# Float32 matmuls on halves and quarters of TensorE's columns instead of split operands, and scores by row pairs inside the V projection

## The chip, the cores and the metric

The kernel runs on the 8 NeuronCores of one Trainium2 chip. Each core computes 64 of the 512 tokens and needs nothing from the others. The metric is device time in microseconds (us) of the slowest core. The engines are TensorE (PE in the rows; PEld are its weight loads), VectorE (DVE), ScalarE (ACT), GpSimd (POOL) and SyncE (SP), which here only issues DMAs.

## The reference

One decoder layer on x of shape (1, 512, 1024) in float32, with native sparse attention (NSA) as its mixer:

```python
x = x + nsa_mixer(rmsnorm(x, attn_norm)); x = x + conv_glu_mlp(rmsnorm(x, mlp_norm)); out = rmsnorm(x, final_norm)
# mixer: q (16 heads of 64), kc vc ks vs kw vw (4 kv heads of 64), 48 gates = h @ w_in
# compressed: blocks of 32 tokens, stride 16 -> gelu(blk @ w1) @ w2, softmax of q against 31 blocks
# selected, window: softmax(q k / 8 - slope * distance), causal (all blocks and all 512 tokens are in reach here)
# o = sigmoid(g0) * o_cmp + sigmoid(g1) * o_sel + sigmoid(g2) * o_win;  o @ w_out
# mlp: u = h @ w_up (1024 x 5632); causal convolution of 3 taps over tokens; (silu(g) * a) @ w_down (2816 x 1024)
```

## The kernel before

A core owns 64 tokens and also carries the 2 tokens ahead of them (the halo, for the convolution): 66 rows (`Q`). Keys and values are computed for all 512 tokens of its window.

All weights are 102 tiles of 128 x 1024 float32 (512 KB), loaded by SP in the order of use into a ring of 9 slots, and of 17 once the memory of the normalized input (`hT_h`, `hT_l`) is free, which is after the V projection. A tile that comes next to a slot waits until the old one is used (`slot_of`, and the waits of the SP block).

Precision comes from a split: `x = high + low`, both in the format fp32r, and a product is three fp32r matmuls, high x high, low x high and high x low. ACT makes the high part of each weight tile (`high`, L525), DVE or POOL the low part (`make_low`, L299; one in three on POOL). This is done for 94 of the 102 tiles. The 8 tiles of the compression, the scores, and the products with probabilities are plain float32 matmuls.

The order on each engine is written out by hand, and semaphores join the engines. In order of time:

- Tile by tile the projections for compressed keys and values (`project`, L960 to L962), while DVE makes `hT_l` (L716) and POOL squares the input and adds the squares (L465, L468) for the RMS.
- The query by tokens (`by_tokens`, L969 to L971): 66 rows as the stationary operand, 512 columns of weights moving, 8 tiles.
- Keys of the selected and the window branch; inside the last of the four projections the 9 score units of the selected branch (`score`, L1029; the halo's is L1037), each followed by a mask with bias on DVE (L782), an exponential on ACT and a scaling on POOL.
- The compression (L1056), transposes of the selected branch (L1072), scores of the window branch, then the V projection (L1121) with the transposes of the window branch in its second half.
- Probabilities times values (L1142, one kv head pair of columns per matmul), output projection (8 tiles, `by_tokens` again), residual and second norm.
- The MLP: 11 chunks of 4 up tiles (L1188 to L1190: 66 rows stationary), whose results are copied by ACT, transposed by PE, convolved on POOL (L456) and DVE (L899), passed through SiLU and split again; then 22 down tiles (L1200), and the final norm.

Of the kernel before, what the change touches and what calls it, by code (L numbers as in the profile page):

```python
# [75 lines left out]
SPLIT = [n for n in range(N_END) if not N_W1 <= n < N_V]  # L76

CHUNK = 2
CHUNKS = FT // CHUNK
CW = 2 * CHUNK * P  # L80
CT = 4

AHEAD = 4

WITH_V3 = (UNITS + 3) // 2


RING = 9
SPLIT_RING = 5
LATE = 2 * KT * T * 4 // (D * 4)  # L90
# [38 lines left out]
def low_on_pool(i):  # L129

    return split_index(N_Q) <= i < len(SPLIT) - 3 and i % 3 == 0


def lows(i):

    return sum(low_on_pool(j) == low_on_pool(i) for j in range(i + 1))


def after_v(i, t):

    first = (i - 2) * WITH_V3 + (0, 1, 3, 4)[t]
    return slice(first, first + 1 + t % 2)


def build(nc):
    x_d = nc.dram_tensor("xT", [P, KT, T], F32, kind="ExternalInput").ap()
    xq_d = nc.dram_tensor("x_own", [Q, D], F32, kind="ExternalInput").ap()
# [6 lines left out]
    fg_d = nc.dram_tensor("final_gain", [OWN, D], F32, kind="ExternalInput").ap()  # L154
    out_d = nc.dram_tensor("out", [OWN, D], F32, kind="ExternalOutput").ap()

    with ExitStack() as ctx:
# [24 lines left out]
        wg_h, wg_l = sb("wg_h", [P, KT, GATES], F32R), sb("wg_l", [P, KT, GATES], F32R)  # L182
        x1, hq_h, hq_l = sb("x1", [Q, D]), sb("hq_h", [P, KT, Q], F32R), sb("hq_l", [P, KT, Q], F32R)
        to_rows, to_halo = sb("to_rows", [Q, 2, OWN]), sb("to_halo", [Q, HEADS, HALO])
        rstd = sb("rstd", [P, T])
        sumsq, meansq, rstd_tok = sb("sumsq", [P, TB + 4]), sb("meansq", [P, TB + 4]), sb("rstd_tok", [P, TB + 4])
        half_pow, table_first = sb("half_pow", [P, TB + 4]), sb("table_first", [P, 1])
        u_factor = sb("u_factor", [Q, 1])
# [4 lines left out]
        gate_tok, gates, gates_h = sb("gate_tok", [Q, GATES]), sb("gates", [P, UNITS, 3]), sb("gates_h", [HROWS, HEADS, 3])  # L193
        gel, gel2 = sb("gel", [P, 2, HH, P]), sb("gel2", [P, 2, HH, P])
        bias = sb("bias", [P, 3, T])
        pc, pc_T = sb("pc", [P, UNITS, NC]), sb("pc_T", [NC, GROUPS, GQ])
        mn, mn_c = sb("mn", [P, BRANCHES, UNITS]), sb("mn_c", [P, UNITS])
        sums, rs = sb("sums", [P, 3, UNITS]), sb("rs", [P, 3, UNITS])
# [3 lines left out]
        xT, sq = at(off, "xT_s", [P, KT, T]), at(off + KT * T * 4, "sq", [P, 2, T])  # L202
        diag = sq
        prob = at(off, "prob", [P, UNITS, T])
        place[0] = off + (KT + 2) * T * 4
        oT_h, oT_l = at(off, "oT_h", [P, KT, Q], F32R), at(off + size([P, KT, Q]), "oT_l", [P, KT, Q], F32R)
        hT2_h, hT2_l = (at(off + n * size([P, KT, Q]), name, [P, KT, Q], F32R) for n, name in ((2, "hT2_h"), (3, "hT2_l")))
        result, sq1 = at(off + 4 * size([P, KT, Q]), "result", [OWN, D]), at(off + 4 * size([P, KT, Q]) + D * 4, "sq1", [Q, D])
        assert 4 * size([P, KT, Q]) + 2 * D * 4 <= (KT + 2) * T * 4
# [6 lines left out]
        q_tok = at(off + 2 * size([P, GROUPS, TP]), "q_tok", [Q, D])  # L216
# [7 lines left out]
        aT = late_sb("aT", [P, FT, 2, OWN], F32R)  # L224
        u_tok, uT = late_sb("u_tok", [Q, 2, CW]), late_sb("uT", [P, 2, 2 * CHUNK, Q])
        conv, th = late_sb("conv", [P, 2, 2 * CHUNK, OWN]), late_sb("th", [P, 2, CHUNK, OWN])
        act_s, y_low, fgain = late_sb("act_s", [P, 2, CHUNK, OWN]), late_sb("y_low", [OWN, D]), late_sb("fgain", [OWN, D])

        wh, wl = sb("wh", [P, SPLIT_RING, D], F32R), sb("wl", [P, SPLIT_RING, D], F32R)
        late = place[0]  # L230
# [15 lines left out]
        pool_low, blk_done, bias_done, p_scaled = sem("pool_low"), sem("blk_done"), sem("bias_done"), sem("p_scaled")  # L246
        sq_done, sq_added = sem("sq_done"), sem("sq_added")
        x2_sum = sem("x2_sum")
        conv0, u_factor_done = sem("conv0"), sem("u_factor_done")

        hT_h_done, wh_done, hq_high = sem("hT_h_done"), sem("wh_done"), sem("hq_high")
        row_done, wg_high, q_copied, gate_copied = sem("row_done"), sem("wg_high"), sem("q_copied"), sem("gate_copied")
# [3 lines left out]
        oT_high, x1_squared, hT2_high = sem("oT_high"), sem("x1_squared"), sem("hT2_high")  # L256
        uT_done, a_high, y_copied, x2_squared = sem("uT_done"), sem("a_high"), sem("y_copied"), sem("x2_squared")

        hq_low = sem("hq_low")
        dve_low, hT_done, diag_step, diag_done = sem("dve_low"), sem("hT_done"), sem("diag_step"), sem("diag_done")  # L260
        sumsq_done, wg_done, c2_done, k_done = sem("sumsq_done"), sem("wg_done"), sem("c2_done"), sem("k_done")
# [4 lines left out]
        oT_done, x1_done, hT2_done = sem("oT_done"), sem("x1_done"), sem("hT2_done")  # L266
# [5 lines left out]
        o_first, y_first = sem("out_first_half_ready"), sem("y_first_half_ready")  # L272
        split_used, whole = sem("split_tiles_used"), sem("whole_tiles_used")
        gate_ready, gates_ready, qT_ready = sem("gate_ready"), sem("gates_ready"), sem("qT_ready")
        scores_ready, cmp_ready, tr_ready, o_ready = sem("scores_ready"), sem("cmp_ready"), sem("tr_ready"), sem("o_ready")
        hT2_ready, uT_ready = sem("hT2_ready"), sem("uT_ready")
# [7 lines left out]
        def wait_low(eng, i):  # L284

            eng.wait_ge(pool_low if low_on_pool(i) else dve_low, lows(i))

        def wait_used(eng, n):

            if n in SPLIT:  # L290
                eng.wait_ge(split_used, split_index(n) + 1)
            else:
                eng.wait_ge(whole, n - N_W1 + 1)

        def make_low(eng, engine, i):

            r = i % SPLIT_RING
            eng.wait_ge(wh_done, i + 1)
            engine.tensor_tensor(wl[:, r, :], slots[slot_of(SPLIT[i])[0]][:, :], wh[:, r, :].bitcast(F32), ALU.subtract)\  # L299
                .then_inc(pool_low if low_on_pool(i) else dve_low, 1)  # L300

        def y_wait(eng, h):

            if h == 0:
                eng.wait_ge(y_first, 1)
            else:
                wait_used(eng, N_END - 1)
# [11 lines left out]
        def channel(i, c):  # L319

            return CHUNK * i + c % CHUNK + c // CHUNK * FT

        def slope(unit):
            return tab[rows(unit), C_SLOPE + unit:C_SLOPE + unit + 1]

        def pt_unit(eng, copy, n, done):

            eng.wait_ge(tr_ready, n + 1)
            src = tr[n % 2]
            b, u = divmod(n, UNITS)  # L330
            if b == BRANCHES:
                if u < 2:
                    src, dst = src[0:NC, :].rearrange("p (g c) -> p g c", g=2), pc_T[:, 2 * u:2 * u + 2, 0:R * OWN]
                else:
                    src, dst = src[0:NC, 0:HROWS].rearrange("p (g c) -> p g c", g=GROUPS), pc_T[:, :, R * OWN:GQ]
            elif u < TILES:
                src, dst = src[:, :].rearrange("p (k c) -> p k c", c=P), pt[:, b, :, u // 2, u % 2 * P:u % 2 * P + P]
            else:
                src, dst = src[:, 0:TB * HROWS].rearrange("p (k g c) -> p k g c", k=TB, g=GROUPS), pt[:, b, :, :, R * OWN:GQ]
            copy(dst, src).then_inc(done, 1)  # L340
# [40 lines left out]
        def _(pool):  # L381
# [90 lines left out]
            for n in range(3):  # L472
                bias_unit(n)
# [835 lines left out]
```

## Time and profile before

| what | value |
|---|---|
| median of 3 runs (lowest, highest) | 331.96 us (330.94, 332.64) |
| the profiled execution: time / span of its slowest core | 331.31 us / 328.1 us |
| busy in the span: PE, DVE, POOL, ACT | 82%, 68%, 55%, 47% |
| the eight cores' spans | 325.4 to 328.1 us |
| granted clock of PE, mean of each core | 0.942 to 0.957 |
| chain that ended last, by engine | PE 46%, DVE 24%, POOL 17%, ACT 5% |

The span runs from the first to the last instruction of the slowest core; the device time holds some 3 us more around it. Busy shares are averages over stages with different limits, so the section of rows below begins with a table by stage. In the chain the largest single lines are POOL conv L456 (10%), DVE conv L899 (8%), and the low parts of the split, wl L299 (7% on POOL and 7% on DVE).

### The profile page before, as it was taken

The numbers are of one execution on the slowest core, as the hardware profiler recorded it, in microseconds if no ns is written. First come the engines' busy times: TensorE is split into PE (matmuls) and PEld (weight loads), VectorE is DVE, ScalarE is ACT, GpSimd is POOL, SyncE is SP. The second block draws the span as 40 slices with busy tenths as digits, with TensorE's granted clock in tenths as the row PEclk, the third lists the DMA queues.
The fourth block names the chain that finished last, engine by engine and source line by source line (L and its number), as shares of the span: only waits on it lengthen the run. The fifth ranks groups of instructions, "written<-read, shape, count | busy, mean of one in ns | idle before, by whom it ended". The sixth has DMA issues, their size and how long they took to land.

```text
span 328.1 us, 3522 instructions; the slowest of 8 cores (325.4 to 328.1 us)
## 1 busy us (share of the span) xinstructions
PE 267.9 (82%) x1189; PEld 173.4 (53%) x1189; DVE 224.7 (68%) x320; ACT 155.4 (47%) x255; POOL 180.9 (55%) x166
## 2 busy tenths in 40 slices
PE   0559989999999799979999888875975977659690
PEld 0328746884389637858676444432542543436350
DVE  1699699234324664643113679999999999999983
ACT  3662155632412382215214595655655673656542
POOL 2799448694361071910200579676676769755901
PEclk9999999999999999979999999998979789995896
DMA  6999657720039801100799868975969888660001
GB/s 151 353 329 329 201 137 236 232 71 1 0 79 287 277 1 64 66 0 0 216 325 296 258 232 256 293 235 170 286 225 252 241 267 253 192 203 0 0 0 32
DMA packets 16318, 57.79 MB, mean 176 GB/s; under 512 B 1835, under 2 KB 2347, under 8 KB 16301
## 3 DMA queue, kind: packets, MB, share of 16 engines
q1 hardware_dynamic: 15581, 56.38, 55.9%
q10 hardware_dynamic: 720, 1.20, 1.2%
q8 instruction: 9, 0.15, 0.2%
q14 instruction: 8, 0.07, 0.1%
HBM read 57.30 MB, written 0.26 MB: 175 GB/s over the span
## 4 chain that ended last, share of the span: by engine, by line
PE 46%; DVE 24%; POOL 17%; ACT 5%; issue 4%; DMA 3%; DVEq 0%; POOLq 0%; ACTq 0%; SPq 0%
POOL conv L456 10%; DVE conv L899 8%; POOL wl L299 7%; DVE wl L299 7%; PE bank L1121 6%; PE bank L1029 5%; PE bank L1142 5%; PE bank L1056 4%; PE bank L960 4%; DVE hT_l L716 4%; PE bank L962 3%; PE bank L961 3%; ACT wh L525 3%; DMA xT_s<-xT 3%; PE bank L969 2%
## 5 line engine op out<-in xcount | busy, mean ns | idle before, releaser
L525 ACT ACTIVATE wh<-slot 128x1024 fp32r<-128x1024 f32 x94 | 97.2, 1051 | 42.7 <-PE bank L962 14.0
L299 POOL TENSOR_TENSOR wl<-slot,wh 128x1024 fp32r<-128x1024 f32 x29 | 77.3, 2665 | 62.1 <-ACT wh L525 62.0
L299 DVE TENSOR_TENSOR wl<-slot,wh 128x1024 fp32r<-128x1024 f32 x65 | 97.4, 1514 | 17.6 <-ACT wh L525 17.5
L1188 PE MATMUL bank<-wh,hT_h 128*66 128x512 f32 x88 | 38.0, 432 | 17.0 <-DVE wl L299 11.7
L899 DVE SCALAR_TENSOR_TENSOR conv<-uT,vec,conv 128x64 f32<-128x64 f32 x88 | 44.3, 543 | 4.9 <-POOL conv L456 0.7
L456 POOL TENSOR_SCALAR conv<-uT,vec 128x64 f32<-128x64 f32 x44 | 33.5, 774 | 17.0 <-ACT uT L532 17.0
L960 PE MATMUL bank<-hT_h,wh 128*128 128x512 f32 x64 | 28.2, 440 | 15.4 <-DVE hT_l L716 14.1
L1189 PE MATMUL bank<-wh,hT_l 128*66 128x512 f32 x88 | 37.3, 424 | 0.0
L1190 PE MATMUL bank<-wl,hT_h 128*66 128x512 f32 x88 | 37.0, 421 | 0.0
L1188 PEld LDWEIGHTS bank<-wh,hT_h 128*66 128x66 f32 x88 | 13.0, 148 | 31.0 <-DVE wl L299 14.7
L421 POOL TENSOR_SCALAR bias<-tab 128x512 f32<-128x512 f32 (+1 forms) x18 | 13.3, 744 | 28.6 <-DVE mn L782 28.6
L1200 PE MATMUL bank<-wh,aT 128*128 128x512 f32 x44 | 21.5, 489 | 8.8 <-DVE wl L299 4.7
L960 PEld LDWEIGHTS bank<-hT_h,wh 128*128 128x128 f32 x64 | 12.3, 192 | 27.4 <-issue 17.7
L961 PE MATMUL bank<-hT_h,wl 128*128 128x512 f32 x64 | 25.7, 402 | 0.0
L962 PE MATMUL bank<-hT_l,wh 128*128 128x512 f32 x64 | 25.6, 400 | 0.0
L782 DVE CUSTOM_DVE_ANT_0 prob<-bank,bias 128x512 f32<-128x512 f32 (+1 forms) x18 | 12.4, 690 | 15.0 <-PE bank L1029 12.6
L538 ACT ACTIVATE prob<-prob,mn 128x512 f32<-128x512 f32 (+1 forms) x18 | 13.0, 720 | 16.5 <-DVE mn L782 16.3
L1200 PE MATMUL bank<-wl,aT 128*128 128x512 f32 x44 | 19.5, 443 | 0.0
L1200 PEld LDWEIGHTS bank<-wh,aT 128*128 128x128 f32 x44 | 9.8, 222 | 16.6 <-DVE wl L299 8.9
L446 POOL TENSOR_SCALAR prob<-prob,rs 128x512 f32<-128x512 f32 (+1 forms) x18 | 14.3, 814 | 7.3 <-DVE rs L792 7.3
L1190 PEld LDWEIGHTS bank<-wl,hT_h 128*66 128x66 f32 x88 | 13.0, 148 | 9.3 <-issue 1.9
L1029 PE MATMUL bank<-kT,qT 64*128 64x512 f32 x32 | 16.7, 628 | 0.0
(163 smaller groups left out, 454.2 us busy)
## 6 DMA issues: line engine op xcount, KB each, us to landing
slot<-weights SPq DMA_DIRECT2D x102, 512.0 KB, 5.8
xT_s<-xT SPq DMA_DIRECT2D x4, 512.0 KB, 10.4
tab<-positions ACTq DMA_DIRECT2D x1, 673.5 KB, 9.5
x<-x_own SPq DMA_DIRECT2D x1, 264.0 KB
fgain<-final_gain SPq DMA_DIRECT2D x1, 256.0 KB, 8.4
out<-result SPq DMA_DIRECT2D x2, 128.0 KB, 2.3
wg<-w_gate ACTq DMA_DIRECT2D x1, 192.0 KB, 8.8
w2k<-w_k ACTq DMA_DIRECT2D x1, 128.0 KB, 11.1
```

Source lines behind the costliest of these rows:

```text
L299: engine.tensor_tensor(wl[:, r, :], slots[slot_of(SPLIT[i])[0]][:, :], wh[:, r, :].bitcast(F32), ALU.subtract)\
L456: g_.tensor_scalar(conv[:, i % 2, c, :], uT[:, i % 2, c, HALO:Q], vec[:, V_TAP + 2 * 2 * FT + m:V_TAP + 2 * 2 * FT + m + 1], vec[:, V_CB + ...
L525: a.activation(wh[:, i % SPLIT_RING, :], slots[slot_of(n)[0]][:, :], ACT.Copy).then_inc(wh_done, 1)
L899: v_.scalar_tensor_tensor(conv[:, c % 2, m, :], uT[:, c % 2, m, tap:tap + OWN], gain(V_TAP + tap * 2 * FT + channel(c, m)), conv[:, c % 2, ...
L960: t_.matmul(dst[:, :], wh[:, s, c], hT_h[:, k, :], start=(k == 0), stop=False)
L961: t_.matmul(dst[:, :], wl[:, s, c], hT_h[:, k, :], start=False, stop=False)
L962: m = t_.matmul(dst[:, :], wh[:, s, c], hT_l[:, k, :], start=False, stop=(k == KT - 1))
L1029: m = t_.matmul(dst[:, :], qT[half(g), j:j + 2, :].rearrange("p j t -> p (j t)"), kT[b][half(g), g // 2, :], start=True, stop=True)
L1188: t_.matmul(dst, hT2_h[:, k, :], wh[:, s, cs], start=(k == 0), stop=False)
L1189: t_.matmul(dst, hT2_l[:, k, :], wh[:, s, cs], start=False, stop=False)
L1190: m = t_.matmul(dst, hT2_h[:, k, :], wl[:, s, cs], start=False, stop=(k == KT - 1))
L1200: m = t_.matmul(sc[h][:, :], a_, w_[:, s, 512 * h:512 * h + 512], start=(f == 0 and w_ is wh), stop=(f == FT - 1 and w_ is wl))
```

## The change

Query, output, up and down projections no longer split anything: their tiles are used as plain float32, straight from the slots. To keep the narrow token side from wasting the array, each is cut by columns: the 64 own tokens are a stationary operand of 64 columns that is used twice, once for each half of the weights' columns, with results on PSUM partitions 0 to 63 and 64 to 127; the halo sits in a stationary operand of 32 columns (of which 2 tokens count) that is used four times, for each quarter of the weights' columns, on partitions 0, 32, 64 and 96:

```diff
-            def by_tokens(n, dst, h, high, low, first, last):
-                s = parts(n)
-                cs = slice(512 * h, 512 * h + 512)
-                t_.matmul(dst[0:Q, :], high, wh[:, s, cs], start=first, stop=False)
-                t_.matmul(dst[0:Q, :], low, wh[:, s, cs], start=False, stop=False)
-                return t_.matmul(dst[0:Q, :], high, wl[:, s, cs], start=False, stop=last)
+            def by_tokens(n, own, halo, h, first, last):
+                wait_tile(pe, n)
+                w = slots[slot_of(n)[0]]
+                for z in range(2):
+                    t_.matmul(own[OWN * z:OWN * z + OWN, :], h[:, HALO:Q], w[:, DH * z:DH * z + DH], start=first, stop=last)
+                for q in range(4):
+                    m = t_.matmul(halo[HTOK * q:HTOK * q + HTOK, 0:DQ], h[:, 0:HTOK], w[:, DQ * q:DQ * q + DQ], start=first, stop=last)
+                m.then_inc(whole, 1)
```

So the residual, the second norm and the output also lie on 128 partitions, 64 tokens times two halves of the columns; sums over a row's two halves (four quarters for the halo) are made by small matmuls with the constant matrices `halves` and `quarters`. The up projection has 6 chunks (five of 4 blocks, one of 2) instead of 11; the halo's matmuls of two k come together. The two quarters of the halo are added by DVE after the transposes (`conv_halo`).

```diff
+                for k in range(KT):
+                    n = up_tile(c, k)[0]
+                    wait_tile(pe, n)
+                    for z in range(SIDES):
+                        t_.matmul(bank[c % 2][OWN * z:OWN * z + OWN, 0:w], hT2[:, k, :], side(k, z), start=(k == 0), stop=(k == KT - 1))
+                    if k % 2:
...
+                        for kk in (k - 1, k):
+                            for z in range(SIDES):
+                                r = HTOK * (SIDES * (kk % 2) + z)
+                                m = t_.matmul(bank[2 + c % 2][r:r + HTOK, 0:w], hT2h[:, kk, :], side(kk, z), start=(kk < 2), stop=(kk >= KT - 2))
```

The split stays for 12 tiles (the keys' and values' projections over 512 tokens); all their low parts are now made by DVE, and its ring has 3 places instead of 5. The weight ring has 10 slots, and 14 more after the V projection (24 instead of 17).

Probabilities times values write 64 columns per kv head, the two heads of a pair in turn on the two halves. The squares for the RMS go from POOL to ACT (`ACT.Square`, 8) and DVE (three additions), and POOL no longer runs while DVE makes `hT_l`.

The scores of both branches move into the V projection's first nine steps (a step is one quarter of a tile's contraction for 128 tokens: six fp32r matmuls), two at a time, on the upper and the lower 64 rows of the array; the halo rows of both branches are one unit. The transposes of all units come in the steps after that and behind them:

```diff
+            def scores(i):
...
+                if i:
+                    pe.wait_ge(masked, 2 * i)
+                for e in range(2):
+                    m = t_.matmul(tr[e][:, :], qT[half(e), j:j + 2, :].rearrange("p j t -> p (j t)"), kT[b][half(e), h, :], start=True, stop=True)
+            def with_v(step):
+                if step < SPAIRS:
+                    scores(step)
+                elif step == SPAIRS:
+                    halo_scores()
+                else:
+                    for n in range(2 * (step - SPAIRS - 1), 2 * (step - SPAIRS)):
+                        transposes(n)
```

On PE, inside the last key projection before (`bank3` is its result, `kT0` the selected branch's keys, `bank4` and `bank5` take scores in turn):

```order
L1029 MATMUL bank5<-kT0_72,qT_70 128x512
L960 MATMUL bank3<-hT_h_113,wh_111 128x512
L961 MATMUL bank3<-hT_h_113,wl_112 128x512
L962 MATMUL bank3<-hT_l_114,wh_111 128x512
L1029 MATMUL bank4<-kT0_72,qT_70 128x512
```

and on PE now, one step of the V projection with the pair of scores behind it and the next step's first matmul (`bank6` and `bank7` take the pair, `kT1` is the window branch's keys):

```order
L1071 MATMUL bank3<-wl_114,hT_h_115 128x512
L973 MATMUL bank6<-kT1_73,qT_70 128x512
L973 MATMUL bank7<-kT1_73,qT_70 128x512
L1071 MATMUL bank0<-wh_113,hT_h_115 128x512
L1071 MATMUL bank0<-wh_113,hT_l_116 128x512
```

The scores have left the key projections, and six V matmuls stand between two pairs of them where three matmuls stood between two single ones.

On PE, one tile of the output projection before (`oT_h`, `oT_l` are the split attention output):

```order
L969 MATMUL bank4<-wh_111,oT_h_92 66x512
L970 MATMUL bank4<-wh_111,oT_l_93 66x512
L971 MATMUL bank4<-wl_112,oT_h_92 66x512
L969 MATMUL bank5<-wh_111,oT_h_92 66x512
L970 MATMUL bank5<-wh_111,oT_l_93 66x512
L971 MATMUL bank5<-wl_112,oT_h_92 66x512
```

and now the last two tiles of it, the two transposes of the residual and the first two tiles of the up projection:

```order
L909 MATMUL bank4<-slot4_121,oT_93 64x512 x2
L911 MATMUL bank5<-slot4_121,oT_93 32x256 x4
L909 MATMUL bank4<-slot5_122,oT_93 64x512 x2
L911 MATMUL bank5<-slot5_122,oT_93 32x256 x4
L1103 MATMUL bank6<-ident_49,x1_56 128x128 x4
L1107 MATMUL bank7<-ident_49,x1h_57 128x128 x2
L1138 MATMUL bank0<-slot6_123,hT2_94 64x512 x2
L1138 MATMUL bank0<-slot7_124,hT2_94 64x512 x2
L1145 MATMUL bank2<-slot6_123,hT2h_95 32x512 x2
L1145 MATMUL bank2<-slot7_124,hT2h_95 32x512 x2
```

Six matmuls of 66 rows and 512 columns have become two of 64 rows and 512 columns and four of 32 rows and 256 columns, and in the up projection four and four of 512 columns for two tiles where twelve stood.

## Rows read from the trace of the kernel before

**Rows 1.** Table by stages: stretch, us, busy (count) of PE, PEld, DVE, ACT, POOL; clock, DMA, GB/s

```profile
11.70:43.90 32.20, 27.37 (x101) 19.05 (x101) 29.62 (x23) 12.96 (x17) 25.66 (x17) 1.00 0.80 275
43.90:56.80 12.90, 12.90 (x75) 8.09 (x73) 12.55 (x13) 7.09 (x8) 8.73 (x5) 1.00 0.81 231
56.80:91.90 35.10, 35.10 (x132) 20.96 (x130) 11.75 (x25) 15.23 (x32) 20.40 (x25) 1.00 0.24 73
91.90:106.30 14.40, 14.40 (x130) 14.40 (x130) 5.92 (x14) 3.12 (x5) 6.70 (x10) 1.00 0.69 201
106.30:123.90 17.60, 15.59 (x79) 7.89 (x76) 11.29 (x30) 10.62 (x23) 6.42 (x7) 1.00 0.42 139
123.90:157.30 33.40, 30.39 (x162) 24.50 (x162) 16.18 (x23) 10.78 (x19) 10.59 (x10) 0.95 0.08 30
157.30:174.90 17.60, 17.60 (x73) 13.02 (x73) 1.49 (x6) 1.81 (x7) 2.35 (x1) 1.00 0.97 296
174.90:188.40 13.50, 12.28 (x58) 7.17 (x58) 8.12 (x11) 7.90 (x13) 4.04 (x2) 1.00 0.84 276
188.40:320.60 132.20, 102.28 (x396) 58.33 (x396) 122.87 (x173) 79.67 (x126) 91.27 (x68) 0.91 0.64 193
320.60:328.10 7.50, 0.00 (x0) 0.00 (x0) 2.74 (x4) 1.90 (x5) 0.91 (x3) 0.66 0.15 35
```

**Rows 2.** Groups by line of the MLP stage, 188.4 to 320.6 us

```profile
L299 DVE TENSOR_TENSOR wl<-slot,wh 128x1024 fp32r<-128x1024 f32 x43 | 60.3, 1420 | 1.0 <-ACT wh L525 1.0
L299 POOL TENSOR_TENSOR wl<-slot,wh 128x1024 fp32r<-128x1024 f32 x21 | 57.2, 2722 | 17.0 <-ACT wh L525 16.8
L899 DVE SCALAR_TENSOR_TENSOR conv<-uT,vec,conv 128x64 f32<-128x64 f32 x88 | 44.3, 543 | 4.9 <-POOL conv L456 0.7
L456 POOL TENSOR_SCALAR conv<-uT,vec 128x64 f32<-128x64 f32 x44 | 33.5, 774 | 17.0 <-ACT uT L532 17.0
```

**Rows 3.** Timeline of PE, last key projection to compression: start, us, engine, line

```profile
73.00 0.39 PE L960 MATMUL bank<-hT_h,wh 128*128 128x512 f32 x1
73.68 0.39 PE L960 MATMUL bank<-hT_h,wh 128*128 128x512 f32 x1
...
74.13 0.39 PE L962 MATMUL bank<-hT_l,wh 128*128 128x512 f32 x1
74.45 1.12 PE L1029 MATMUL bank<-kT,qT 64*128 64x512 f32 x2
75.50 0.50 PE L960 MATMUL bank<-hT_h,wh 128*128 128x512 f32 x1
...
76.39 1.12 PE L1029 MATMUL bank<-kT,qT 64*128 64x512 f32 x2
...
90.02 1.90 PE L1037 MATMUL bank<-kT,q_halo 128*32 128x512 f32 x4
91.86 14.56 PE L1056 MATMUL bank<-blk,slot 128*128 128x128 f32 x128
```

**Rows 4.** Timeline of DVE and POOL in the first 46 us

```profile
10.81 11.61 DVE L716 SCALAR_TENSOR_TENSOR hT_l<-xT_s,vec,hT_h 128x512 fp32r<-128x512 f32 x8 [3.01 <-ACT hT_h L549]
...
22.34 4.29 DVE L299 TENSOR_TENSOR wl<-slot,wh 128x1024 fp32r<-128x1024 f32 x2
```

**Rows 5.** Timeline of DVE, later stretches

```profile
43.20 2.35 DVE L299 TENSOR_TENSOR wl<-slot,wh 128x1024 fp32r<-128x1024 f32 x2
...
115.50 0.69 DVE L782 CUSTOM_DVE_ANT_0 prob<-bank,bias 128x512 f32<-128x512 f32 x1 [0.72 <-PE bank L1029]
...
128.16 0.49 DVE L847 TENSOR_TENSOR pc<-bank,tab 128x128 f32<-128x128 f32 x2 [3.53 <-PE bank L1037]
...
132.40 2.76 DVE L299 TENSOR_TENSOR wl<-slot,wh 128x1024 fp32r<-128x1024 f32 x2
```

**Rows 6.** Timeline of PE, transposes of two units in the V projection

```profile
147.59 1.03 PE L1072 MATMUL bank<-ident,prob 128*128 128x128 f32 x8
```

**Rows 7.** Table by stretch, as Rows 1, while DMA was the busiest

```profile
20.00:30.00 10.00, 7.54 (x31) 5.38 (x30) 10.00 (x7) 2.79 (x4) 9.40 (x7) 1.00 0.99 330
```

More of the change, by code:

```diff
@@ L292, in wait_used @@
             else:
[L293 to L307, printed above, removed]
+                eng.wait_ge(whole, WHOLE.index(n) + 1)
         def rows(unit):
@@ L797, in _, with masks @@
-            factors(0)
-            for h in range(PAIRS):
-                keys(1, h)
+            keys(1, 0)
+            lows(i_v + 1)
+            keys(1, 1)
+            lows(i_v + 2)
+            def masks(first, end):
+                for n in range(first, end):
+                    r, i = score_rows(n), 2 * (n // 4) + n % 2
+                    dve.wait_ge(scores_ready, n // 2 + 1)
+                    dve.wait_ge(bias_done, i + 1)
+                    v_.tensor_tensor_reduce(prob[r, n, :], tr[n % 2][r, :], bias[r, i % BIASES, :], 1.0, 10 * MASKED, ALU.add, ALU.min,
+                                            mn[r, n:n + 1]).then_inc(masked, 1)
@@ L887, in _ @@
[L887 to L892 removed]
+            masks(8, 10)
+            factors(0)
+            lows(i_v + 3)
@@ new lines, in _ @@
+                for g in (2 * h, 2 * h + 1):
+                    m = t_.matmul(bank[h][half(g), 0:GQ], vc[:, g * HD:g * HD + HD], pc_T[:, g, :], start=False, stop=True)
+                m.then_inc(o_ready, 1)
+            for j in range(KT):
+                if j % R == 0:
+                    pe.wait_ge(oT_even, 2 * (j // R + 1))
+                    pe.wait_ge(oT_odd, 2 * (j // R + 1))
+                by_tokens(N_OUT + j, sc[0], sc[1], oT[:, j, :], j == 0, j == KT - 1)
+            pe.wait_ge(x1_done, 1)
@@ L1194, in down @@
-            def down(f, h):
-                s = parts(N_DOWN + f)
-                pe.wait_ge(aT_done, f // CHUNK + 1)
-                a_ = aT[:, f, :, :].rearrange("p e t -> p (e t)")
-                for w_ in (wh, wl):
-                    m = t_.matmul(sc[h][:, :], a_, w_[:, s, 512 * h:512 * h + 512], start=(f == 0 and w_ is wh), stop=(f == FT - 1 and w_ is wl))
-                return m
-            last = FT - SPLIT_RING
-            for f in range(last):
-                if f == 1:
-                    channels(CHUNKS - 1)
-                down(f, 0)
-                down(f, 1).then_inc(split_used, 1)
@@ new lines, in _ @@
+            for f in range(FT):
+                if f == 2:
+                    channels(CHUNKS - 1)
+                wait_tile(pe, N_DOWN + f)
+                if f % CHUNK == 0:
+                    pe.wait_ge(act_done, f // CHUNK + 1)
+                for h in range(2):
+                    m = t_.matmul(sc[0][OWN * h:OWN * h + OWN, :], aT[:, f, :], slots[slot_of(N_DOWN + f)[0]][:, 512 * h:512 * h + 512],
+                                  start=(f == 0), stop=(f == FT - 1))
+                m.then_inc(whole, 1)
@@ L1217, in head_order @@
+            pe.wait_ge(x2_squared, 1)
+            t_.matmul(sc[1][:, DQ + 2:DQ + 3], halves[:, :], sumsq[:, TB + 4:TB + 5], start=True, stop=True).then_inc(rows_ready, 1)
 def head_order():
```

956 lines of the change are left out of this document (444 added, 512 removed).

## The prediction

> **What bounds the kernel now.** I read the page's busy shares first (PE 82%, DVE 68%), then a table by stages, since these shares mix stages with different limits. In [rows 1] look at which engine is busy for the whole of a stretch. From 43.9 to 106.3 us it is PE. In the MLP, 188.4 to 320.6, it is DVE: 122.87 of 132.2 us, with PE at 102.28. The groups of that stretch [rows 2] say what DVE does there: 60.3 us are low parts of weight tiles, 44.3 the convolution; POOL spends another 57.2 on low parts. So the MLP pays for the split, not for matmuls. Elsewhere the split is hidden, and PE time is what counts.
>
> Then the timeline of PE for prices [rows 3]. Three fp32r matmuls of 512 columns take 0.68 us, start to start (73.00 to 73.68). A plain float32 matmul of 512 columns stands as two instructions ("x2"): the halo's scores, two matmuls, four instructions, run from 90.02 to 91.86, so 0.46 each, 0.92 a matmul. Plain float32 thus costs four columns' time where the split costs three; the change can win on PE only if matmuls on different columns of the array run at the same time.
>
> **The unknown.** No matmul of this trace writes PSUM partitions from 32, 64 or 96 on, so no row shows two column parts running together. Two bounds: one after the other (every instruction at its 0.46 us), or together. I take together, two instructions at a time. The reason is in the shapes: the 32-column scores in [rows 3] cost no less per instruction than a full array would, so the idle columns bring nothing by themselves, and other weights can stand there. Why two and not four for the quarters: the rows of PE start in program order, and a float32 matmul's second instruction must wait for its first, which uses the same columns. In A A B B C C D D, then, B's first runs beside A's second, C's first beside B's second: two at any time.
>
> The Trainium skill (page "TensorE: Matmul & The Clock Gate", section "Part 3: Packing small matmuls") says that matmuls on different column groups run concurrently and gives 2.38 times for three groups, 0.79 a group. An estimate by it: halves (168 us one after the other) at 1.59, quarters (110) at 3.17, 141 us against my 139, so 302 in the end. No row here shows it, and it alone speaks for four quarters at a time.
>
> **What a switch costs.** Scores use 64 rows of the array between matmuls of 128. From one such score to the next is 1.94 us (74.45 to 76.39); its parts, three fp32r and one float32, are 0.68 + 0.92 = 1.60 [rows 3]. I take the difference, 0.34, for each trip to another cutting of the array and back; halves and quarters make one such trip per query or output tile and one per two up tiles. Both bounds: 0, and 0.34 plus an unpaired instruction at each end of a group.
>
> **Stage by stage**, as difference to [rows 1].
>
> - *Input projection, 32.2 us.* `hT_l` takes 1.45 us each, 11.61 for eight, while POOL squares [rows 4]; a low part, twice as large, takes 2.15 at that time (4.29 for two) and 1.18 when POOL rests (2.35 for two) [rows 5]. POOL now waits, so a `hT_l` should take some 0.75, and the first group ends 6 us earlier, at about 18.6 instead of 24.7. Behind it three groups at 24 x 0.227 = 5.45, ten small sums (1.6, estimate from the 0.11 us per instruction of 14.4 us for 128 in [rows 3]) and one float32 matmul: 37.5 instead of 43.9. **-6.4.** The new ACT squares and DVE additions, about 10 us in a row, are hidden behind groups 1 and 2 with 1 us to spare; without that cover up to 4 come back.
> - *Query, 12.9 us.* A tile: halves 4 x 0.46 / 2 = 0.92, quarters 8 x 0.23 / 2 = 0.92, trip 0.34: 2.18. Eight tiles 17.4, gates 2 (32 short instructions, estimate at half the 0.11 of a 128-column one in [rows 3]): **+6.5**.
> - *Keys, 35.1 us.* Four projections at 5.45 and the transposes 1.1: 22.9. The scores have left: **-12.2**.
> - *Compression, 14.4:* unchanged.
> - *From there to the values, 51.0 us (17.6 + 33.4).* A pair of scores waits for both masks of the pair before it, and all V matmuls behind it on PE wait too. A cycle is a pair 1.05 (74.45 to 75.50 [rows 3]), two masks 1.5 (0.69 each [rows 5], and their read), wake-up 0.1: 2.7, and a V step of 6 x 0.227 = 1.37 fits in it. Eight cycles 21.6. DVE does more between masks: the compressed softmax, 4.2 (128.16 to 132.40 [rows 5]), a low part 1.4, the GELU's tail 1 (estimate): 6.6. Then the halo step 1.37 + 1.84 + 0.2 = 3.4; seven steps with two units of transposes, 1.37 + 0.9 ([rows 6], 1.03 to the modelled end) + 0.1: 16.6; six units left over 3.5; first copies 0.5. Sum 52.2: **+1.2**. ACT's exponentials (0.9 each) and POOL's scalings lie beside it.
> - *Values, 17.6 us.* The same count of instructions, now in pairs: 8.9. **-8.7.**
> - *Output and norm, 13.5 us.* 17.4 + 0.5 + 2.7 (residual 0.7, transposes 0.6, gain 0.7, three wake-ups): 20.6, the 2.7 an estimate from like shapes in [rows 5]. **+7.1.**
> - *MLP, 132.2 us.* Two up tiles: 8 instructions of halves and 8 of quarters at 0.46 in pairs, 3.68, trip 0.34: 4.02. 22 such: 88.4. Transposes of the chunks 5. Down: 22 x 0.92 = 20.2. Sum 113.6: **-18.6.** Gone on DVE are 60.3 us of low parts; it keeps 44.3 of convolution and some 8, in 113 us; POOL keeps 33.5 [rows 2]. These are the covers under which a chunk's convolution costs nothing. What is late next is PE.
> - *End, 7.5 us:* one pass over 128 partitions for two over 64, one more small matmul: -0.1.
>
> Sum -31.2: a span of 328.1 - 31.2 = 296.9; the profiled execution had 331.31 around it, 3.2 more, and lay 0.65 below the median, which is within the runs shown. **300 us.**
>
> *DMA.* 512 KB (0.524 MB) at 330 GB/s [rows 7] is 1.6 us a tile. After the V projection 64 tiles are to be fetched into 24 slots: 102 us, from about 143 to 245. The last down tile is used near 290, so DMA is not the bound; it becomes the bound if PE drops under 1.6 us an up tile (forecast 2.0). On SP's queue tiles no longer wait for a low part, only for their use.
>
> **The rivals.**
>
> 1. *Quarters four at a time, switches free.* Query and output tile 1.38, two up tiles 2.76: 40 us less, 260, close to DMA's floor (245 plus the last tile and the end, 255). For it: the 0.34 is measured on another cutting. Against it: the order A A B B above. 22%.
> 2. *Switches drain the array.* Then the first and the last instruction of each group run alone: +0.92 per two up tiles, +0.69 per query and output tile, 31 us in all: 331, no change at worst, 320 to 330 if partly. For it: the score in [rows 3] starts 0.32 behind the matmul ahead of it (74.13 to 74.45) where 0.23 is usual. Against it: that is a small gap, not a whole instruction. 13%.
> 3. *Column parts share something and overlap badly: slower.* All matmuls on halves and quarters, one after the other, are 59 (query, output) + 162 (up) + 40 (down) + 17 (values) = 278 us; overlapped twofold 139. My gain of 31 is used up when they take 170, an overlap of 1.64. With 1.4 it is 360, with none, and row pairs of scores serial too (+7), 446. For it: nothing in this trace shows an overlap, and the two parts' moving operands have to be read at the same time. Against it: the parts have their own weights and their own PSUM partitions. 20%.
>
> The skill's rule that bears on the second (page "TensorEngine Tiling (Array Packing)", section "Key Properties") is that changing the tiling mode, not just the tile, drains TensorE. By that rule the time would be rival 2's. The trace agrees with some cost, 0.34 us a trip. No run here shows how much of it is draining.
>
> **How the numbers follow.** Forecast, 280 to 318 us, 45%; rival 1 22%; rival 2 13%, of which 3 near no change and 1 above; rival 3 20%. A measurement of this kernel can tell about 0.5%. Faster: 45 + 22 + 9 = 76%; within 0.5%: 3%; slower 21%. The range from 256 (rival 1 with DMA's floor) to 340 (an overlap of 1.55) leaves out most of rival 3 and little below. The likeliest's own range is 280 to 318: an up pair between 3.3 and 4.8 us.
>
> **What would show it.** Start to start of two up tiles: 4.0 forecast, 2.8 rival 1, 4.9 rival 2, over 6 rival 3. Start of the second half's first instruction while the first half's second still runs. `hT_l` at 0.7 to 0.8 us. First query matmul near 37.5 us, compression from about 80 to 94, values about 9 us, MLP about 114 with PE busy nearly throughout and DVE at half. The prediction is wrong if the up tiles wait for DMA, if DVE and not PE ends the V projection's steps by more than 7 us, or if halves run one after the other.

## The result and the profile after

The changed kernel takes 260.83 us (median of 8 runs, 260.2 to 261.43) against 331.92 us: a ratio of 0.7856, 95% interval 0.784 to 0.7873. It is faster by 71 us; 300 was forecast. The profiled execution took 261.13 us with a span of 259.3. In three of the six executions of each of three versions below (half the trips, and the two that group everything) one die shows a granted clock near 0.92 and the time is some 16 us longer; the times and ratios given are those of the others.

The page of the changed kernel: busy time, two rows of the span in 40 slices, and the chain.

```profile
PE 240.1 (93%) x1429; PEld 127.7 (49%) x1429; DVE 99.5 (38%) x248; ACT 68.3 (26%) x131; POOL 56.6 (22%) x111
...
PEclk9999999979999999999999999999999999999997
DMA  6999955996202898020005999999999999999301
...
PE 62%; issue 21%; POOL 7%; DVE 4%; DMA 3%; ACT 1%; POOLq 0%; SPq 0%; DVEq 0%; ACTq 0%
```

DVE went from 68% to 38% and POOL from 55% to 22%; PE is busy nearly everywhere, and DMA from slice 23 on. The table by stages, columns as in [rows 1] (stretch, us, busy of PE, PEld, DVE, ACT, POOL, then clock, DMA share, GB/s):

```profile
38.40:54.60 16.20, 16.20 (x129) 5.47 (x128) 8.69 (x11) 3.65 (x5) 0.00 (x0) 1.00 0.79 228
54.60:79.40 24.80, 24.80 (x108) 20.42 (x107) 8.60 (x10) 9.22 (x15) 13.41 (x16) 0.93 0.39 123
79.40:93.90 14.50, 14.50 (x131) 14.47 (x130) 4.18 (x9) 1.47 (x2) 0.00 (x0) 1.00 0.70 205
93.90:140.40 46.50, 45.56 (x253) 30.35 (x252) 26.30 (x71) 22.83 (x52) 15.11 (x22) 1.00 0.25 80
140.40:149.00 8.60, 8.59 (x72) 4.80 (x72) 0.51 (x2) 0.44 (x2) 0.00 (x0) 1.00 1.01 314
149.00:164.00 15.00, 13.59 (x104) 3.48 (x102) 2.24 (x6) 1.53 (x6) 0.00 (x0) 1.00 1.00 323
164.00:253.10 89.10, 89.06 (x520) 26.77 (x520) 28.41 (x114) 12.41 (x25) 19.67 (x47) 1.00 0.87 292
253.10:259.30 6.20, 0.41 (x4) 0.30 (x2) 1.60 (x3) 0.72 (x2) 0.55 (x1) 0.74 0.11 42
```

Against [rows 1], as changes in us:

| stage | forecast | measured |
|---|---|---|
| input projection (to 38.4) | -6.4 | -5.5 |
| query and gates | +6.5 | +3.3 |
| keys | -12.2 | -10.3 |
| compression | 0 | +0.1 |
| from there to the values | +1.2 | -4.5 |
| values | -8.7 | -9.0 |
| output and norm | +7.1 | +1.5 |
| MLP | -18.6 | -43.1 |
| end | -0.1 | -1.3 |
| sum | -31.2 | -68.8 |

37.6 us were missed, 24.5 of them in the MLP. There DVE has 28.41 us of work in 89.1 where it had 122.87 in 132.2, and PE 89.06: the bound has moved from the split to matmuls, as forecast, but these take less time than forecast. The timeline of PE in the changed kernel (start, us, engine, line; "x8" are instructions, two to a float32 matmul):

```profile
38.41 1.08 PE L909 MATMUL bank<-slot,hq 128*64 128x512 f32 x4
39.42 0.64 PE L911 MATMUL bank<-slot,hq 128*32 128x256 f32 x8
39.99 1.08 PE L909 MATMUL bank<-slot,hq 128*64 128x512 f32 x4
...
164.04 1.94 PE L1138 MATMUL bank<-slot,hT 128*64 128x512 f32 x8 [0.57 <-DVE hT L827]
165.90 1.06 PE L1145 MATMUL bank<-slot,hT2h 128*32 128x512 f32 x8
166.90 0.65 PE L1138 MATMUL bank<-slot,hT 128*64 128x512 f32 x2
...
235.74 17.39 PE L1162 MATMUL bank<-slot,aT 128*64 128x512 f32 x80
```

Read starts, not lengths, since ends are modelled. Two up tiles take 166.90 - 164.04 = 2.86 us: halves (L1138) 1.86, quarters (L1145) 1.00, for the same number of instructions of 512 columns. The down rows give the length of one: 80 instructions, two at a time, in 17.39 us with one modelled end in it, so 0.43 each. So halves ran two at a time (4 x 0.43 = 1.71 and 0.15 on top) and quarters four at a time (2 x 0.43 = 0.85 and 0.15 on top). A small window tells the same of the query's quarters: at 39.42 us four instructions stand in one row, at 39.72 eight:

```profile
39.42 0.42 PE L911 MATMUL bank<-slot,hq 128*32 128x256 f32 x4
...
39.42 0.64 PE L911 MATMUL bank<-slot,hq 128*32 128x256 f32 x8
```

All four quarters' first instructions go together, then all four second ones.

### The profile page after: what moved, and what is told of

It is laid out like the page before. It is cut to its first block, busy times and chain, and to the rows that moved or that the text cites. A ratio compares the mean times of both kernels' runs of the same rounds, so it can differ in the third digit from the quotient of the medians.

```text
span 259.3 us, 3615 instructions; the slowest of 8 cores (257.7 to 259.3 us)
## 1 busy us (share of the span) xinstructions
PE 240.1 (93%) x1429; PEld 127.7 (49%) x1429; DVE 99.5 (38%) x248; ACT 68.3 (26%) x131; POOL 56.6 (22%) x111
## 4 chain that ended last, share of the span: by engine, by line
PE 62%; issue 21%; POOL 7%; DVE 4%; DMA 3%; ACT 1%; POOLq 0%; SPq 0%; DVEq 0%; ACTq 0%
POOL conv L469 7%; PE bank L1071 7%; PE bank L898 7%; PE bank L909 6%; PE bank L899 6%; PE bank L900 6%; PE bank L994 6%; PE bank L1138 4%; PE bank L911 4%; DMA xT_s<-xT 3%; PE bank L1089 3%; PE bank L1011 3%; PE bank L973 3%; PE bank L1145 2%; DVE prob L732 1%
## 5 line engine op out<-in xcount | busy, mean ns | idle before, releaser
L1138 PE MATMUL bank<-slot,hT 128*64 128x512 f32 (+1 forms) x192 | 43.1, 569 | 0.6 <-DVE hT L827 0.6
L469 POOL TENSOR_SCALAR conv<-uT,vec 128x64 f32<-128x64 f32 x44 | 18.6, 440 | 48.5 <-ACT uT L517 48.5
L1138 PEld LDWEIGHTS bank<-slot,hT 128*64 128x64 f32 x192 | 11.6, 136 | 27.1 <-issue 25.7
L855 DVE SCALAR_TENSOR_TENSOR conv<-uT,vec,conv 128x64 f32<-128x64 f32 x88 | 21.1, 282 | 8.8 <-POOL conv L469 3.7
L1145 PE MATMUL bank<-slot,hT2h 128*32 128x512 f32 (+1 forms) x192 | 23.9, 569 | 0.0
L510 ACT ACTIVATE wh<-slot 128x1024 fp32r<-128x1024 f32 x12 | 12.6, 1053 | 40.5 <-DMA slot<-weights 29.0
L660 DVE TENSOR_TENSOR wl<-slot,wh 128x1024 fp32r<-128x1024 f32 x12 | 16.3, 1366 | 15.2 <-ACT wh L510 15.2
L1162 PE MATMUL bank<-slot,aT 128*64 128x512 f32 x88 | 19.3, 594 | 0.0
L994 PEld LDWEIGHTS bank<-blk,slot 128*128 128x128 f32 x128 | 14.4, 192 | 0.1
L994 PE MATMUL bank<-blk,slot 128*128 128x128 f32 x128 | 14.5, 275 | 0.0
L1071 PE MATMUL bank<-wh,hT_h 128*128 128x512 f32 x32 | 14.1, 441 | 0.0
```

The source lines that it names most:

```text
L469: g_.tensor_scalar(conv[:, c % 2, side, b, :], uT[:, c % 2, side, b, HALO:Q], vec[:, V_TAP + 2 * 2 * FT + m:V_TAP + 2 * 2 * FT + m + 1], v ...
L660: v_.tensor_tensor(wl[:, r, :], slots[slot_of(SPLIT[i])[0]][:, :], wh[:, r, :].bitcast(F32), ALU.subtract).then_inc(dve_low, 1)
L855: v_.scalar_tensor_tensor(conv[:, c % 2, side, b, :], uT[:, c % 2, side, b, tap:tap + OWN], gain(V_TAP + tap * 2 * FT + m), conv[:, c % 2, ...
L994: m = t_.matmul(bank[2 * c + h][:, 0:P], w, blk[:, c, m_, :, :].rearrange("p g n -> p (g n)"), start=(m_ == 0), stop=(m_ == CJ - 1))
L1071: m = t_.matmul(bank[t][:, :], h_[:, k, ts], w_[:, s, 512 * kk:512 * kk + 512], start=(k == 0 and h_ is hT_h and w_ is wh), stop=(k == KT ...
L1138: t_.matmul(bank[c % 2][OWN * z:OWN * z + OWN, 0:w], hT2[:, k, :], side(k, z), start=(k == 0), stop=(k == KT - 1))
```

## Experiments

Each kernel is the changed one with the edit shown, unless said otherwise; "..." stands for code left out. Those with one time ran once; the others several times, with a ratio to the kernel before.

### What lets them run together: the place or the width

```diff
-                                r = HTOK * (SIDES * (kk % 2) + z)
+                                r = HTOK * (SIDES * (kk % 2) + z) if kk < 2 or kk >= KT - 2 else 0
```

> In the up projection the halo's 32-column matmuls of the four middle row tiles of every chunk all write PSUM partitions 0 to 31 (so the halo's sums are other numbers); the first and last pair of each chunk stay as they are. Theory A (four quarters run together because they stand on four different column groups): a middle pair of up tiles takes 1.87 + 8 x 0.43 = 5.3 us beside 2.87 for an outer pair of the same chunk; ten such pairs and two of half the width, 11 x 2.5 = 27 us, about 288 us in all. Rival B (an instruction with 32 stationary columns is just short, about 0.12 us, wherever it stands): middle pairs stay at 2.87, 261 us.

Measured 288.82 us. One chunk of it holds both cases, the timeline of PE:

```profile
174.37 3.62 PE L1145 MATMUL bank<-slot,hT2h 128*32 128x512 f32 x8
177.92 1.94 PE L1138 MATMUL bank<-slot,hT 128*64 128x512 f32 x8
179.79 1.07 PE L1145 MATMUL bank<-slot,hT2h 128*32 128x512 f32 x8
180.78 1.94 PE L1138 MATMUL bank<-slot,hT 128*64 128x512 f32 x8
```

Eight quarters on one column group take 3.55 us (8 x 0.43 and 0.13), on four groups 0.99.

The Trainium skill (page "TensorE: Matmul & The Clock Gate", section "Part 3: Packing small matmuls — row/col tiling"), which the prediction drew on, has 2.38 times for three column groups. The trace here shows more: for four groups 8 x 0.43 against 2 x 0.43 us, 4.0 times, changes of cutting aside.

The counterpart for halves:

```diff
+                        o = OWN * z if k < 2 or k >= KT - 2 else 0
-                        t_.matmul(bank[c % 2][OWN * z:OWN * z + OWN, 0:w], ...
+                        t_.matmul(bank[c % 2][o:o + OWN, 0:w], ...
```

> In the up projection both sides' 64-column matmuls of the four middle row tiles of every chunk write PSUM partitions 0 to 63 (so the sums are other numbers); the first and last pair of each chunk stay. Theory A (two at a time because on different column halves): a middle pair takes 2.87 + 4 x 0.43 = 4.6 us, 11 x 1.7 = 19 us more, about 280 us. Rival B (the width decides, not the place): 2.87 and 261 us.

Measured 279.69 us, and in the timeline of PE 3.58 us for eight instructions where 1.87 stood:

```profile
179.25 1.94 PE L1139 MATMUL bank<-slot,hT 128*64 128x512 f32 x8
181.12 1.06 PE L1146 MATMUL bank<-slot,hT2h 128*32 128x512 f32 x8
182.11 3.65 PE L1139 MATMUL bank<-slot,hT 128*64 128x512 f32 x8
185.69 1.06 PE L1146 MATMUL bank<-slot,hT2h 128*32 128x512 f32 x8
```

The place decides in both. The two runs undid half of the up projection each, for 28 and 19 us; twice their sum is 94, so with no packing in the up projection alone the change would have ended near 355 us (estimate), slower than before.

### The order: what waits for what

The forecast gave quarters two at a time because a matmul's second instruction must wait for its first, and would hold up all behind it. These runs test that rule on the halves.

```diff
-                    for z in range(SIDES):                 # A B, A' B'
-                        t_.matmul(... hT2[:, k, :], side(k, z) ...)
                     if k % 2:
+                        for z in range(SIDES):             # A A', B B'
+                            for kk in (k - 1, k):
+                                t_.matmul(... hT2[:, kk, :], side(kk, z) ...)
```

> Same work, another order: in each pair of up tiles both matmuls of the first column half are issued, then both of the second (A A' B B' where it was A B A' B'; four instructions on the same columns in a row, then four on the others). Theory of the forecast (instructions start in program order, and one whose columns are busy holds up all behind it): seven instruction times instead of four for the halves, +1.28 us, so 4.1 us per pair and about 261 + 20 x 1.28 = 287 us. Rival (every column group has its own line of waiting instructions, so B starts beside A): 2.87 us per pair, 261 us. A short look-ahead would lie between.

Measured 261.42 us: unchanged. Its timeline of PE has the same 1.88 us for the eight, and within a small window at 164.1 two instructions run from the very start, though the four of the first column half were issued ahead of any of the second:

```profile
164.05 0.66 PE L1140 MATMUL bank<-slot,hT 128*64 128x512 f32 x2 [0.57 <-DVE hT L827]
...
164.05 1.94 PE L1140 MATMUL bank<-slot,hT 128*64 128x512 f32 x8 [0.57 <-DVE hT L827]
165.93 1.06 PE L1146 MATMUL bank<-slot,hT2h 128*32 128x512 f32 x8
```

So the rule of the forecast is wrong: an instruction whose columns are free overtakes waiting ones. How many? The same edit on the version with one trip per chunk (below), in blocks of eight:

```diff
-                    for z in range(SIDES):
-                        t_.matmul(... hT2[:, k, :], side(k, z) ...)
+                    if k == KT - 1:
+                        for z in range(SIDES):
+                            for kk in range(KT):
+                                t_.matmul(... hT2[:, kk, :], side(kk, z) ...)
```

> The run with one trip per chunk, with the eight matmuls of the first column half issued before the eight of the second: sixteen instructions on the same columns stand ahead of the first on the others. If instructions start however far behind a waiting one they stand (each column group has its own line), 250.5 us as there, or 1 to 2 more where PE now waits for eight tiles at once. If the look-ahead holds only some eight instructions, part of each block runs alone: a chunk's halves take up to 13.7 us instead of 6.8, up to 5.5 x 6.8 = 37 us more, 288 us.

Measured 288.56 us. The timeline of PE, a whole block and then rows of three small windows in it:

```profile
158.50 13.74 PE L1154 MATMUL bank<-slot,hT 128*64 128x512 f32 x32
172.18 3.64 PE L1161 MATMUL bank<-slot,hT2h 128*32 128x512 f32 x32
...
164.30 0.59 PE L1154 MATMUL bank<-slot,hT 128*64 128x512 f32 x1
...
165.16 0.65 PE L1154 MATMUL bank<-slot,hT 128*64 128x512 f32 x2
...
166.93 0.59 PE L1154 MATMUL bank<-slot,hT 128*64 128x512 f32 x1
```

One at a time up to 165.16 (two starts in 0.86 us from 164.30, so 0.43 each), two at a time up to 166.93, then one at a time again. 32 instructions take 13.68 us; the first four ran at the lower clock (0.54 granted from 158.50 to 161.72, about 1.5 us lost), the rest is 28 instruction times of 0.43 and one change of cutting. So only four pairs ran together: the second half's first instruction started when the first half's 13th did, past the three that still waited. That is 12 instruction times more in each of 5.5 chunks, 28 of the 38 us. Most of the rest are waits of PE for ACT (8.5 us), since all halves of a chunk now stand behind the transposes of the chunk before.

The rule "past three waiting ones" gives a number for blocks of four: pairs from the fifth instruction on, 12 instruction times. In matmuls of two instructions, that is one whole matmul overtaken. On the version with everything together (below):

```diff
+                    if k % 4 == 3:
+                        for z in range(SIDES):
+                            for kk in range(k - 3, k + 1):
+                                t_.matmul(... hT2[:, kk, :], side(kk, z) ...)
```

> The run with everything together (251.2 us), with the halves of a group of four row tiles issued as four matmuls on the first column half and then four on the second. How many waiting matmuls an instruction can overtake decides: none, eight matmul times of 0.854 instead of four per group, 11 x 3.42 = 38 us more, 289 us; one (as the blocks of eight showed in their middle), first two and last two alone, six matmul times, 11 x 1.71 = 18.8 us more, 270 us; two, five matmul times, 9.4 us more, 260.6 us; three or more, no change, 251 us.

Measured 270.81 us, and the timeline of PE has 163.12 - 157.77 = 5.35 us for the 16 instructions, 12 times 0.43 and the change of cutting:

```profile
157.77 5.42 PE L1154 MATMUL bank<-slot,hT 128*64 128x512 f32 x16 [0.57 <-DVE hT L827]
163.12 1.92 PE L1161 MATMUL bank<-slot,hT2h 128*32 128x512 f32 x16
```

The Trainium skill (page "TensorE: Matmul & The Clock Gate", section "Part 3: Packing small matmuls — row/col tiling") has matmuls start and end strictly in program order, with weight loads alone pulled ahead. By that rule A A' B B' would need seven instruction times, 3.0 us. The traces here disagree: 1.88 us, and 12 times, not 15, in a block of four. For float32 matmuls on separate columns the measurement decides.

### What a trip between halves and quarters costs, and why

```diff
-                        for kk in (k - 1, k):      # quarters of two row tiles
+                        for kk in range(k - 3, k + 1):   # of four, behind the halves of four
```

> Up projection: halves of four row tiles, then quarters of four, where it was two and two: 11 trips between the cuttings instead of 22, same matmuls. Theory A (a matmul instruction of 512 columns takes 0.427 us and a trip 0.3): 11 x 0.3 = 3.3 us less, 257.5 us, and a group of four tiles takes 16 x 0.427 / 2 + 8 x 0.427 / 2 = 5.1 plus 0.3 = 5.4 us. Theory B (0.46 and a trip of 0.1): 1.1 us less, 259.7 us. Rival C (PE's gain is given back to tiles that arrive late, since DMA is busy for the whole of the stretch): 260 to 261 us with waits of PE for weights.

Measured 0.7754 (0.7725 to 0.7784) of the kernel before, 257.02 to 257.61 us: 3.6 us less. The six chunks have four trips each, and the last one's are of half width, so the run leaves out 12 of 24 trips, not 11 of 22 as counted before it: 0.30 each. Its timeline of PE has 5.44 us for four tiles (163.46 to 168.90) where two pairs take 5.72 (2 x 2.86):

```profile
163.46 3.65 PE L1138 MATMUL bank<-slot,hT 128*64 128x512 f32 x16 [0.56 <-DVE hT L827]
167.04 1.92 PE L1145 MATMUL bank<-slot,hT2h 128*32 128x512 f32 x16
168.90 0.38 PE L1151 MATMUL bank<-sumsq,halves 128*128 128x1 f32 x2
```

So a trip costs 0.28 to 0.30 us, near the 0.34 that the forecast read off the score round trip in [rows 3]. What it consists of:

```diff
+   # four middle row tiles: own half on columns 0 to 63, then two halo matmuls beside it
...
+   t_.matmul(bank[c % 2][0:OWN, 0:w], hT2[:, kk, :], side(kk, z), ...)
+   for r in (OWN, OWN + HTOK):
+       m = t_.matmul(bank[2 + c % 2][r:r + HTOK, 0:w], hT2h[:, kk, :], side(kk, z), ...)
```

> In the four middle row tiles of every chunk of the up projection each 64-column matmul (on columns 0 to 63, both sides) is followed by two 32-column ones on columns 64 to 95 and 96 to 127, so the columns never overlap but the cutting changes after each (the sums are other numbers, and the halo's come to lie elsewhere). Theory A (a change of cutting waits until the array is empty, and the trip of 0.3 us is that and the filling): a trio takes 0.85 + 0.85 + 0.3 = 2.0 us, a middle pair of tiles 8.0 where 2.87 stood, 11 x 5.1 = 57 us more, 318 us. Theory B (only columns count, and cuttings may stand side by side): a trio 0.85, a pair 3.4, 267 us.

Measured 317.49 us, and the timeline of PE:

```profile
166.68 1.07 PE L1145 MATMUL bank<-slot,hT 128*64 128x512 f32 x2
167.69 1.05 PE L1147 MATMUL bank<-slot,hT2h 128*32 128x512 f32 x4
168.67 1.07 PE L1145 MATMUL bank<-slot,hT 128*64 128x512 f32 x2
```

A trio takes 1.99 us: the 32-column matmuls, on columns that nobody uses, start only when the 64-column one is through (0.85 and 0.15). So a change of cutting waits for what runs, whatever its columns, 0.15 us each way. The Trainium skill (page "TensorEngine Tiling (Array Packing)", section "Key Properties") says that changing the tiling mode drains TensorE. This trace agrees, 1.99 against 0.85. Rival 2 had the mechanism right and its price wrong: the two halves of a group end together, so no instruction is left to run alone.

### The gates and the clock

```diff
             for k in range(KT):
                 t_.matmul(sc[1][0:OWN, 0:GATES], ...)
+            for k in range(KT):
                 m = t_.matmul(sc[1][OWN:OWN + HTOK, 0:GATES], ...)
```

> The sixteen gate matmuls change only in order: eight of 64 columns, then eight of 32, so one trip between the two cuttings is left of fifteen changes. Theory A (a change of cutting costs 0.15 us each way, 0.3 a trip): the stretch of 3.58 us loses 14 x 0.15 = 2.1 us and comes to 1.5; if the clock then stays at the full level in the keys' projections, another 1.6 us goes: about 257 to 259 us. Rival B (these matmuls are slow in themselves, 0.22 us each, and a change costs 0.05): 0.7 us less, 260 us.

Measured 0.7774 (0.7749 to 0.7799), 257.67 to 258.14 us. The tables by stretch, the changed kernel first, then this run:

```profile
51.04:54.62 3.58, 3.58 (x36) 2.63 (x33) 0.00 (x0) 1.05 (x2) 0.00 (x0) 1.00 1.00 296
54.62:57.73 3.11, 3.11 (x9) 2.47 (x8) 0.00 (x0) 2.95 (x4) 0.00 (x0) 0.51 0.97 296
57.73:79.40 21.67, 21.67 (x100) 17.95 (x99) 8.60 (x10) 6.27 (x12) 13.41 (x16) 0.99 0.30 98
```

```profile
51.02:52.88 1.86, 1.86 (x37) 1.74 (x33) 0.00 (x0) 1.05 (x2) 0.00 (x0) 1.00 0.95 302
52.88:56.00 3.12, 3.12 (x16) 2.57 (x15) 0.00 (x0) 2.97 (x4) 0.00 (x0) 1.00 0.98 298
```

Grouping takes 1.7 us off the gates (14 changes of cutting, 0.12 each). And where the changed kernel's clock is at its lower level (0.51, 1.2 GHz) for 3.11 us behind 3.58 us of short, alternating matmuls, it stays at the full 2.4 GHz behind 1.86 us of grouped ones: 9 instructions against 16 in the same time. Whether the changes of cutting or the length of the stretch decides, these two runs do not separate.

### Scores by row pairs

```diff
-   qT[half(e), j:j + 2, :] ..., kT[b][half(e), h, :]
+   qT[half(0), j:j + 2, :] ..., kT[b][half(0), h, :]
```

> In the V projection both matmuls of a score pair use the first 64 rows of the array (so the second one's scores are other numbers). Theory (the two run together because they stand on different row halves; the chain pair, masks, next pair sets the step): each of eight cycles grows by two instructions, 0.85 us, 2.64 to 3.5, 7 us in all, 268 us. Rival (the pair is hidden beside V matmuls or masks): 261 us.

Measured 267.88 us. Its timeline of PE has score pairs at 96.00 and 99.50, a cycle of 3.5 us against 2.64 (95.63 to 98.27) in the changed kernel:

```profile
96.00 1.98 PE L973 MATMUL bank<-kT,qT 64*128 64x512 f32 x4
99.50 1.98 PE L973 MATMUL bank<-kT,qT 64*128 64x512 f32 x4
```

Row halves run side by side too, and the cycle does hang on the pair.

### What bounds it next, and a faster version

```diff
-                        for kk in (k - 1, k):
-                            for z in range(SIDES):     # the halo's quarters
+                        if k == 1:
+                            for kk in (k - 1, k):
+                                for z in range(SIDES):
...
```

> The up projection leaves out the halo's matmuls but for the first pair of each chunk. Theory A (PE bounds the MLP): 15 full pairs lose 2.87 - 1.75 = 1.1 us and three of half width 0.6: 18 us, 243 us. Rival B (DMA is next: 64 tiles at 1.6 us from about 143 us on, the last near 245): PE waits for tiles within the up projection, and the time comes to 248 to 255 us.

Measured 252.19 us, in the range of rival B. The first row is one of its waits (engine, line, releaser: us, times, longest), the second a stretch of its table:

```profile
PE bank L1165 <- DMA slot<-weights: 6.5, 15, 1.1
```

```profile
180.00:200.00 20.00, 20.00 (x108) 6.75 (x106) 11.18 (x45) 4.56 (x8) 8.35 (x21) 1.00 0.99 321
```

Of PE's busy time 15.3 us are gone (240.1 to 224.8), and 6.5 come back as waits of the down projection for tiles; in the up projection, where rival B had them, none show. DMA's engines are then busy without a gap; the floor of 255 us in the prediction was near, and this run and the next two end 3 to 5 us under it.

A better order has to come earlier in the program as well. Two versions group everything: query tiles in pairs and output tiles in fours, the gates' matmuls behind the last halves and the last quarters of the query, the up projection with half the trips or one per chunk.

```diff
+                for n, k in zip(ns, ks):       # by_tokens, over a group of tiles
...
+                    for z in range(2):
+                        t_.matmul(own[OWN * z:OWN * z + OWN, :], h[:, k, HALO:Q], ...)
+                if own_gate:
+                    own_gate()                 # the gates' eight matmuls of 64 columns
+                for n, k in zip(ns, ks):
...
+                    for q in range(4):
+                        m = t_.matmul(halo[HTOK * q:HTOK * q + HTOK, 0:DQ], h[:, k, 0:HTOK], ...)
+                if halo_gate:
+                    halo_gate()                # and of 32
```

> All of it together: query tiles in pairs and output tiles in fours (halves of all, then quarters of all), the gates' 64-column matmuls behind the last halves of the query and the 32-column ones behind its last quarters, the up projection as in the run with half the trips. Theory A (0.3 us a trip): 3.58 + 1.6 for the gates and the clock less about 1, four trips of the query and six of the output (3 us), 3.3 in the MLP: 10 us less, about 251. Theory B (0.1): 5 to 6 us less, 255. Rival C (DMA bounds what follows the V projection): only what lies ahead of it counts, 5 us less, 256.

> As the run before it, with one trip per chunk of the up projection (halves of all eight row tiles, then all quarters; the transposes of the chunk before still stand in the middle of the halves). Theory A: five trips less than there, 1.5 us, about 249.5. Rival C: later releases of the tiles hold up the DMA queue and nothing is won or 1 us lost: 251 to 252.

Measured 0.7575 (0.7546 to 0.7604), 251.11 to 251.74 us, and 0.7553 (0.7517 to 0.7589), 250.38 to 250.88 us. Both beat the changed kernel by some 10 us; the two are hardly told apart. Theory A's 251 held for the first. Its 249.5 for the second did not: 0.8 us were won where 1.5 were expected. On PE the transposes stand between quarters and halves in the first version and between two groups of halves in the second, so only one change of cutting per chunk goes away, six at 0.15 us (estimate 0.9). No wait of PE for DMA shows in either. DMA is already busy from 135 to 140 us in the second (share 1.02) and not in the changed kernel (0.18), so what is saved ahead of the MLP also lets the tiles start earlier.

## Why the prediction was wrong

- **The step that failed** is "two and not four for the quarters", by "the rows of PE start in program order". Quarters ran four at a time. This is 0.92 us per two up tiles and 0.46 per query or output tile: 22 x 0.92 + 16 x 0.46 = 27.6 of the 37.6 us. The argument behind it, that a waiting second instruction holds up those behind it, fell with the runs on order: up to three waiting instructions are overtaken, which is just what four quarters need.
- **Instruction length.** 0.46 us was read from [rows 3], four instructions in 1.84 us start to start; the spacing is 0.43. Some 7 us over the kernel (estimate). The 1.84 end at the first matmul of another cutting (32 columns before it, 128 from it on) and are 4 x 0.43 and 0.13, the excess that eight quarters on one column group show too (3.55 = 8 x 0.43 and 0.13). So a share of a change of cutting was counted into every instruction.
- **The trip**, 0.34 us, came out at 0.28 to 0.30. That it came so near is partly luck: with 0.85 for the float32 matmul in place of 0.92 the same rows of [rows 3] give 0.41 a trip, and they are of another cutting. The rival with the nearest time, 260, had quarters at four and trips free, but 0.46 per instruction: its errors cancelled.
- **From the compression to the values**, 5.7 us too much. DVE's extra work between masks (6.6 us in the sum) lies in its idle time: five of the eight cycles take 2.62 to 2.65 us, and the other three are together 2.7 longer, two of them (3.86 and 3.81) where the compressed values and scores stand between on PE. The transposes and copies to the end (122.86 to 140.41) took 17.6 for 20.6. The first 1.7 us, up to the first score, were not in the sum.
- **The gates** took 3.58 us for 2, and the clock behind them cost 1.6 more: neither was in the sum. The first follows from its own trip price (14 changes at half of 0.34 are 2.4).
- **Right**: halves two at a time; the low parts' going takes DVE and POOL off the MLP's path; the mask cycle (2.64 for 2.7); the values (8.6 for 8.9); `hT_l` (746 ns for 0.75 us). The input's 0.9 us miss lies in its first group, which ended at 19.60 us for 18.6: its first 15 matmuls started 0.42 us apart (11.02 to 17.38), later ones 0.23, and PE waited for nothing between them. The clock column reads 1.00 there, so why they were slow stays open. DMA was not the bound, and was next; but the forecast's condition for it, PE under 1.6 us an up tile, was met (1.43) and no wait of PE for a tile shows, as tiles came in from 140.4 us on (share 1.01), 23.6 us ahead of the first up matmul.
- **Rival 3** is refuted: no loss by overlap shows at all.

## What to carry to other kernels

Where a matmul has few stationary columns, as here, plain float32 on halves or quarters beat a split that cost another engine its time, provided neighbours in the program stand on different columns. In these runs an instruction passed at most three waiting ones, so interleave the column parts in the program and don't issue one part's matmuls in a block of eight (28 instruction times instead of 16 here). Group by cutting: each change costs 0.15 us, and behind 3.58 us of short alternating matmuls the clock was at its lower level, behind 1.86 us of grouped ones it was not.

## What the runs showed of the hardware that I had not expected

- Matmuls are overtaken by later ones on free columns, up to three waiting instructions: 1.88 us for A A' B B', 5.35 for blocks of four, 13.68 for blocks of eight.
- Cuttings don't mix: 1.99 us for a trio on separate columns.
- The convolution became faster though its operations and shapes stayed: on DVE 282 ns for 543, on POOL 440 for 774 [rows 2]. The rows of after:

```profile
L469 POOL TENSOR_SCALAR conv<-uT,vec 128x64 f32<-128x64 f32 x44 | 18.6, 440 | 48.5 <-ACT uT L517 48.5
...
L855 DVE SCALAR_TENSOR_TENSOR conv<-uT,vec,conv 128x64 f32<-128x64 f32 x88 | 21.1, 282 | 8.8 <-POOL conv L469 3.7
```

That fits what `hT_l` showed, DVE and POOL slowing each other while both work on wide tiles; here that was not tested by itself, and it wins no time, since PE is busy for 89.06 of the MLP's 89.1 us.
